# Backward units of a bidirectional recurrence on the off-diagonal quarters of TensorE, their operands loaded twice, and expert weights in three places

## The chip, the cores and the metric

The kernel runs on one core of one Trainium2 chip. The time is that of one execution on the device, in microseconds (us); it is the median of three runs, and one more execution was profiled. All data are 32-bit floats.

## The reference, cut to what matters

One encoder layer on 1024 tokens of 1024 columns: a mixer of three head groups (neighbourhood attention, an RWKV-7 recurrence in both directions, attention into a memory), then a mixture of 16 experts with two per token.

```python
def wkv7_scan(r, w, k, v, kk, a, reverse):
    ...
    def step(state, inp):
        r_t, w_t, k_t, v_t, kk_t, a_t = inp
        sa = jnp.einsum('bhvk,bhk->bhv', state, -kk_t)
        state = (state * w_t[:, :, None, :]
                 + sa[..., None] * (kk_t * a_t)[:, :, None, :]
                 + v_t[..., None] * k_t[:, :, None, :])
        return state, jnp.einsum('bhvk,bhk->bhv', state, r_t)
...
x = x + concat(NA, RWKV, MEM) @ w_out
h = rms_norm(x)
for e in experts:
    out = (silu(h[toks_e] @ w_gate[e]) * (h[toks_e] @ w_up[e])) @ w_down[e] * weight
    y = y.at[toks_e].add(out)
```

The recurrence has 4 heads of 64 and two directions. Gate and up are 1024x512 per expert, down is 512x1024: 2 MB each, 6 MB an expert.

## The kernel before, in words

Stages follow one another, each a block with a barrier: projection, attention (with inverses for the recurrence in its shadow), the recurrence (`scan`, 533 to 662 us), the tail of the recurrence and the output projection with the router (to 834), the experts.

**Recurrence.** The 1024 tokens are 16 chunks of 64. A step i treats chunk i forward and chunk 15 - i backward. Four units run side by side: `UNITS` is direction d by pair of heads p, and a unit holds two heads, one on partitions 0 to 63, the other on 64 to 127. The 128x128 array of TensorE takes a 64x64 product as one quarter of itself: the rows of the operands pick the quarter's row, the partitions of the output its column. In the kernel before each head reads and writes its own half, so the products use two quarters, those of the diagonal.

A unit's step is a chain between engines. TensorE makes the products of the unit's four factors (`products`, lines 1218 and 1222; the latter multiply by `fold` and turn two factors), VectorE masks them into `lm` (line 1285, semaphore `masked`). Then W from state and values (lines 1236, 1238), copied by ScalarE (`w_out`, line 1376); FIRST, the inverse times W (line 1247), copied by ScalarE (`first_out`); LOW (line 1255), added by VectorE (`low_out`, line 1334); U (line 1263), copied by ScalarE (`u_out`); STATE and Y (lines 1272, 1275), taken by VectorE (`s_out`, `y_out`, lines 1342 to 1347). W of the next step needs `s_out` and `y_out`. TensorE's order is written by hand: the products of step i + 1 are made one unit at a time, after W, FIRST, LOW and U of step i. VectorE's order in a step: from step 9 on statistics of finished chunks (lines 1292 to 1313), masks 0 and 1, the four `low_out`, masks 2 and 3, the four `s_out` and `y_out`. TensorE carries out a 32-bit product as two instructions, so the counts of the trace are twice those of the code.

SP loads, per step, two transfers of products (`load_products`, line 1128, three places), eight of inverses (line 1137, four places) and two pieces of `w_out` or of the input x (lines 1185, 1188), each behind waits on `y_sum`, `u_sum`, `low_sum`. GpSimd does nothing in this block.

**Experts.** Expert e: turn its 128 gathered rows (line 1996), gate (line 2026), up (line 2034), down of the expert before (line 2014), each weight 2 MB from HBM. Gate, up and down weights have two places each (`s.wg`, `s.wu`, `s.wd`). SP loads all of them (line 1821), in the order gate, up, down, each behind the wait that its place is free (`gated`, `upped`, `downed`). Rows beyond 128 of an expert go through overflow blocks of 64 rows, in a loop of 8 rounds of 4 nested conditions (`overflow`, `TURN`); five blocks run with this data (lines 2053 to 2081). GpSimd gathers and scatters the rows by indirect transfers (lines 1828, 1916, 1922; in overflow blocks 1940, 1975, 1983), 127 transfers in this block, all of which pass its queue in order. At the end of each block of the program an engine drains (`DRAIN`) before the barrier.

Of the kernel before, what the change touches and what calls it, by code (L numbers as in the profile page):

```python
# [21 lines left out]
I32 = mybir.dt.int32  # L22
# [3 lines left out]
ds = bass.ds  # L26

P = 128
# [5 lines left out]
HD = 64  # L34
# [17 lines left out]
TURN = 4  # L52
# [80 lines left out]
UNITS = [(d, p) for d in range(2) for p in range(RW_PAIRS)]  # L133
# [63 lines left out]
def projection(nc, s):  # L197
# [6 lines left out]
    with ExitStack() as c:  # L204
# [337 lines left out]
        def _(act):  # L542
# [12 lines left out]
            def exponents(d, p):  # L555
                n = 2 * d + p
# [4 lines left out]
                act.activation(s.ec[:, n, :], chunks(cum[d])[:, :, CHUNK - 1], ACT.Exp, scale=-DECAY).then_inc(exped_part, 1)  # L561
# [561 lines left out]

def load_products(sp, s, i):

    for d in range(2):
        src = bass.AP(s.p_dram.tensor, (2 * d * NCH + step_chunk(i, d)) * P * 4 * CHUNK, [[4 * CHUNK, P], [NCH * P * 4 * CHUNK, 2], [1, 4 * CHUNK]])
        sp.dma_start(s.units[i % 3][:, 2 * d:2 * d + 2, :, :].rearrange("p n f t -> p n (f t)"), src).then_inc(s.unit_in[i % 3], 16)


def load_inverses(sp, s, i):

    for q, (h, half) in enumerate(HALVES):
        for d in range(2):
            matrix = ((d * 2 + h) * NCH + step_chunk(i, d)) * 2 + half
            src = bass.AP(s.t_dram.tensor, matrix * SIDE * SIDE, [[SIDE, SIDE], [P * SIDE * SIDE, 2], [1, SIDE]])
            sp.dma_start(s.ring[q * SIDE:(q + 1) * SIDE, i % 4, 2 * d:2 * d + 2, half * SIDE:(half + 1) * SIDE], src).then_inc(s.ring_in[i % 4], 16)
# [5 lines left out]
def scan(nc, s):  # L1143
# [6 lines left out]
    with ExitStack() as c:  # L1150
# [13 lines left out]
        st, stp = (t.rearrange("p (n v) -> p n v", n=NU) for t in (st, stp))  # L1164
        sq = s.sq = sq.rearrange("p (b a n v) -> p b a n v", b=2, a=2, n=RW_PAIRS)
# [15 lines left out]
        def _(sp):  # L1181
            def load_piece(n):
                k, half = n // 2, slice(n % 2 * 512, n % 2 * 512 + 512)
                if k < KD:
                    sp.dma_start(s.w_out[:, k, half], s.inp["w_out"][k * P:(k + 1) * P, half]).then_inc(s.w_out_in, 16)
                else:
                    t = k - KD
                    sp.dma_start(s.x1[:, t, half], s.inp["x"][t * P:(t + 1) * P, half]).then_inc(s.x1_in[t // 2], 16)

            def load_pieces(i):  # L1190
                load_piece(2 * (i - 2))
                if i >= 3:
                    sp.wait_ge(low_sum, NU * (i - 1))
                load_piece(2 * (i - 2) + 1)

            for i in range(2, NCH):
# [6 lines left out]
                load_pieces(i)  # L1203
            for i in range(NCH, NCH + 2):
                sp.wait_ge(y_sum, NU * (i - 2))
                load_pieces(i)

        @block.tensor
        def _(pe):
            def products(i, n):  # L1210
                if n == 0:
                    pe.wait_ge(s.unit_in[i % 3], 32 * (i // 3 + 1))
                f = s.units[i % 3]
                if i:
                    pe.wait_ge(masked, (i - 1) * NU + n + 1)
                for m in range(2):
                    for p0, p1 in HEADS:
                        pe.matmul(ps[p0:p1, n, 0, m * P:(m + 1) * P].rearrange("p (f t) -> p f t", f=2), f[p0:p1, n, 2 + m, :], f[p0:p1, n, 0:2, :],  # L1218
                                  start=True, stop=True)
                for m in range(2):  # L1220
                    for p0, p1 in HEADS:
                        mm = pe.matmul(ps[p0:p1, n, 0, 2 * P + m * HD:2 * P + (m + 1) * HD], f[p0:p1, n, 2 + m, :], s.fold[p0:p1, :], start=True, stop=True)  # L1222
                mm.then_inc(prods, 1)

            for n in range(NU):
                products(0, n)
            for i in range(NCH):
                f, t_inv, b = s.units[i % 3], s.ring[:, i % 4], i % 2
                for n, (d, p) in enumerate(UNITS):
                    at, ch = i * NU + n, step_chunk(i, d)  # L1230
                    pe.wait_ge(masked, at + 1)
                    pe.wait_ge(s_out, at + 1)
# [1125 lines left out]
```

## Time and profile before

| | |
|---|---|
| three runs | 1296.57, 1297.59, 1298.43 us |
| median | 1297.59 us |
| profiled execution | 1299.76 us, span 1298.0 us |
| mean granted TensorE clock | 0.964 |
| busy: TensorE, weight loads, VectorE, ScalarE, GpSimd | 1184.6, 663.9, 549.3, 308.0, 201.4 us |
| instructions of TensorE | 9806 products, 9806 weight loads |
| moved by DMA | 240 MB, mean 185 GB/s |
| recurrence | 533 to 662 us |
| fixed experts | 834 to 1192 us |
| overflow blocks | 1195 to 1279 us, last write 1283 |

The span is the time between the first and the last record of the profile. PE is TensorE, PEld its weight loads, DVE VectorE, ACT ScalarE, POOL GpSimd, SP SyncE; a q behind a name is its sequencer, where DMA issues and drains are. Ends of matmuls are modelled, so the pace of a stream is read from its starts. "x64" merges that many instructions. What stands in brackets is idle time before and what ended it; "issue" is a wait for nothing that the profile shows.

### The profile page before, as it was taken

What the parts mean: (1) busy time and instruction counts of PE and PEld (TensorE: products, weight loads), DVE (VectorE), ACT (ScalarE), POOL (GpSimd) and SP (SyncE); (2) the same over time, 40 slices, a digit from 0 to 9 for tenths busy, and PEclk for the clock granted to TensorE, in tenths of its full rate; (3) what the DMA queues carried; (4) which work ended last, traced back from release to release, by engine and by line L of the source; (5) the groups of instructions that cost most, each with busy time, mean ns of one, the idle gap of its engine ahead of it and who ended that gap; (6) DMA issues with size and microseconds to landing.
All of it is one profiled execution on the core that took longest, in us unless ns stands there. A gap on an engine that the chain in (4) does not pass through costs nothing. (4 is left out here: it accounts for less than half of the span.)

```text
span 1298.0 us, 24045 instructions
## 1 busy us (share of the span) xinstructions
PE 1184.6 (91%) x9806; PEld 663.9 (51%) x9806; DVE 549.3 (42%) x1308; ACT 308.0 (24%) x788; POOL 201.4 (16%) x248
## 2 busy tenths in 40 slices
PE   6999999999998888999999999299999999998783
PEld 5534444444444666899964556144444444444442
DVE  4358355999692554555744344211211111111010
ACT  5153117222303666433421222000000000000000
POOL 0201310300001233000000011301012333321121
PEclk9989999999998999999999998599999999999987
DMA  8411531312204623255515514338989898989990
GB/s 312 107 27 47 175 76 44 135 59 98 49 33 124 147 84 105 56 146 143 144 43 216 209 65 154 122 147 324 381 331 383 326 382 335 381 322 389 402 351 25
DMA packets 110885, 240.00 MB, mean 185 GB/s; under 512 B 36533, under 2 KB 71813, under 8 KB 105401
## 3 DMA queue, kind: packets, MB, share of 16 engines
q1 hardware_dynamic: 94168, 190.15, 41.3%
q0 software_dynamic: 16608, 48.33, 10.8%
q8 instruction: 77, 1.26, 0.4%
q14 instruction: 32, 0.25, 0.1%
HBM read 208.89 MB, written 36.10 MB: 189 GB/s over the span
## 5 line engine op out<-in xcount | busy, mean ns | idle before, releaser
L501 PE MATMUL pj_ps<-hT,pj_w 128*128 128x512 f32 x576 | 254.0, 597 | 0.0
L501 PEld LDWEIGHTS pj_ps<-hT,pj_w 128*128 128x128 f32 x576 | 108.3, 191 | 136.0 <-issue 135.4
L1395 PE MATMUL ps_out<-w_out,mixT 128*128 128x512 f32 x256 | 112.3, 594 | 2.1 <-PEq L2274 1.8
L2014 PE MATMUL ex_py<-wd,ex_hT 128*128 128x512 f32 x256 | 112.6, 593 | 1.0 <-DVE proj L2140 1.0
L2171 DVE TENSOR_TENSOR ex_hid<-ex_pu,ex_sg 128x512 f32<-128x512 f32 x16 | 11.1, 692 | 206.1 <-PE ex_pu L2034 206.1
L2098 ACT ACTIVATE ex_sg<-ex_pg 128x512 f32<-128x512 f32 x16 | 9.6, 597 | 318.4 <-PE ex_pg L2026 318.4
L711 DVE RECIPROCAL mixT<-mixT 128x1024 f32<-128x1024 f32 (+1 forms) x11 | 68.9, 6262 | 24.1 <-ACT mixT L631 19.2
L1395 PEld LDWEIGHTS ps_out<-w_out,mixT 128*128 128x128 f32 x256 | 47.9, 190 | 59.5 <-issue 59.4
L2014 PEld LDWEIGHTS ex_py<-wd,ex_hT 128*128 128x128 f32 x256 | 47.5, 190 | 55.3 <-issue 54.0
L1580 POOL DMA_INDIRECT slot_tokens<-op_entry,op_slot x16 | 15.6, 972 | 292.3 <-DVE op_slot L1708 288.6
L2140 DVE SCALAR_TENSOR_TENSOR proj<-ex_py,idx,proj 128x1024 f32<-128x1024 f32 x16 | 20.5, 1284 | 92.5 <-PE ex_py L2014 92.5
L2026 PE MATMUL ex_pg<-proj 128*128 128x512 f32 x128 | 58.3, 610 | 1.3 <-DVE proj L2133 1.3
L2026 PE MATMUL ex_pg<-mixT,proj 128*128 128x512 f32 x128 | 56.3, 593 | 1.3 <-DVE proj L2133 1.3
L2034 PE MATMUL ex_pu<-mixT,proj 128*128 128x512 f32 x128 | 56.3, 592 | 0.0
L2034 PE MATMUL ex_pu<-proj 128*128 128x512 f32 x128 | 56.3, 592 | 0.0
L505 PE MATMUL pj_ps<-proj,hT 128*128 128x512 f32 x128 | 55.5, 594 | 0.0
L1922 POOL DMA_INDIRECT out<-proj,idx x16 | 16.4, 1022 | 245.6 <-DVE proj L2140 245.6
L1285 DVE TENSOR_TENSOR wd<-sc_ps,cst 128x384 f32<-128x384 f32 x64 | 35.6, 557 | 34.9 <-PE sc_ps L1222 33.7
L1218 PE MATMUL sc_ps<-proj 64*64 64x128 f32 x512 | 41.5, 270 | 1.5 <-PEq L1177 1.0
L2026 PEld LDWEIGHTS ex_pg<-proj 128*128 128x128 f32 x128 | 25.0, 197 | 33.1 <-issue 31.3
L2026 PEld LDWEIGHTS ex_pg<-mixT,proj 128*128 128x128 f32 x128 | 24.2, 190 | 31.7 <-issue 30.1
L505 PEld LDWEIGHTS pj_ps<-proj,hT 128*128 128x128 f32 x128 | 24.2, 190 | 30.5 <-issue 30.5
(318 smaller groups left out, 1974.9 us busy)
## 6 DMA issues: line engine op xcount, KB each, us to landing
wd<-in_moe_w_down SPq DMA_DIRECT2D x21, 2048.0 KB, 9.6
proj<-in_moe_w_gate SPq DMA_DIRECT2D x11, 2048.0 KB, 14.7
proj<-in_moe_w_up SPq DMA_DIRECT2D x11, 2048.0 KB, 20.3
mixT<-in_moe_w_gate SPq DMA_DIRECT2D x10, 2048.0 KB, 15.4
mixT<-in_moe_w_up SPq DMA_DIRECT2D x10, 2048.0 KB
pj_w<-in_w_in SPq DMA_DIRECT2D x18, 512.0 KB, 4.0
products<-pj_unit POOLq DMA_DIRECT2D x4, 2048.0 KB, 10.1
proj<-products SPq DMA_DIRECT2D x32, 256.0 KB, 3.6
```

What stands on the lines that cost most here:

```text
L501: mm = pe.matmul(ps[:, t % 2, half, :], w_tile(t)[:, n, :], s.hT[:, n, half * 512:(half + 1) * 512], start=(n == 0), stop=(n == KD - 1))
L505: mm = pe.matmul(ps[:, t % 2, half, :], s.hT[:, n, b * P:(b + 1) * P], w_v[:, n, :], start=(n == 0), stop=(n == KD - 1))
L711: then(dve.reciprocal(std[:, 0:ln], std[:, 0:ln]))
L1218: pe.matmul(ps[p0:p1, n, 0, m * P:(m + 1) * P].rearrange("p (f t) -> p f t", f=2), f[p0:p1, n, 2 + m, :], f[p0:p1, n, 0:2, :], start=True, ...
L1285: dve.tensor_tensor(lm[:, i % 2, n, :, :].rearrange("p f c -> p (f c)"), ps[:, n, 0, 0:6 * HD], s.l_mask[UNITS[n][0]], ALU.mult).then_inc( ...
L1395: mm = pe.matmul(s.ps_out[:, t % 2, half * 512:(half + 1) * 512], s.mixT[:, k, t * P:(t + 1) * P], s.w_out[:, k, half * 512:(half + 1) * 5 ...
L1580: pool.indirect_dma_start(out=s.tok_dram, out_offset=bass.IndirectOffsetOnAxis(ap=slot[:, k, t:t + 1], axis=0), in_=entry[:, t, k, :], in_ ...
L1922: pool.indirect_dma_start(out=rows, out_offset=bass.IndirectOffsetOnAxis(ap=s.idx[:, e, ROW_WRITE:ROW_WRITE + 1], axis=0), in_=y[:, e % 2, ...
L2014: mm = pe.matmul(py[:, half, :], hT[:, j, :], wd[e % 2][:, j, half * 512:(half + 1) * 512], start=(j == 0), stop=(j == KF - 1))
L2026: mm = pe.matmul(pg[:, :], xT[:, u, j, :], wg[u][:, j, :], start=(j == 0), stop=(j == KD - 1))
L2034: mm = pe.matmul(pu[:, :], xT[:, u, j, :], wu[u][:, j, :], start=(j == 0), stop=(j == KD - 1))
L2140: dve.scalar_tensor_tensor(out=y[:, e % 2, :], in0=py[:, :, :].rearrange("p a n -> p (a n)"), scalar=weight[:, e:e + 1], in1=acc[:, e % 2, ...
```

## The change

Recurrence: `UNITS` is ordered by pair, so that units 0 and 1 are forward and backward of pair 0. Backward units read one half and write the other in W, FIRST, LOW and U; their inverses are stored in the half that this needs; from i = 2 on their factors are loaded once more with the halves exchanged (`load_crossed`, two places), and the products read that copy. STATE and Y are as before. TensorE's order puts products and turns of a pair after W, the products of the other pair after FIRST, its turns after LOW. SP keeps products and inverses; GpSimd loads the exchanged copies and the pieces of `w_out` and x.

Experts: three places for gate and up, the third where the sum x + mixer stood, so SP waits once for `out_in`; SP loads gate and up alone. ScalarE issues the down loads. The overflow loop has 6 rounds of 6.

```diff
-TURN = 4
+TURN = 6
+TURNS = -(-NOV // TURN)
+GU_SETS = 3
...
-UNITS = [(d, p) for d in range(2) for p in range(RW_PAIRS)]
+UNITS = [(d, p) for p in range(RW_PAIRS) for d in range(2)]
...
+def opposite(p0, d):
+    return (p0, p0 + HD) if d == 0 else (HD - p0, P - p0)
...
+def load_crossed(pool, s, i):
+    for p0, p1 in HEADS:
+        src = bass.AP(s.p_dram.tensor, ((2 * NCH + step_chunk(i, 1)) * P + HD - p0) * 4 * CHUNK, [[4 * CHUNK, HD], [NCH * P * 4 * CHUNK, 2], [1, 4 * CHUNK]])
+        pool.dma_start(s.crossed[p0:p1, i % 2, :, :, :].rearrange("p n f t -> p n (f t)"), src).then_inc(s.crossed_in[i % 2], 16)
...
+            for i in range(2, NCH + 2):
+                if i >= 3:
+                    pool.wait_ge(y_sum, NU * (i - 2))
+                if i < NCH:
+                    load_crossed(pool, s, i)
+                load_piece(2 * (i - 2))
+                if i >= 3:
+                    pool.wait_ge(low_sum, NU * min(i - 1, NCH))
+                load_piece(2 * (i - 2) + 1)
...
+            def factors(i, n):
+                d, p = UNITS[n]
+                crossed = d == 1 and i >= 2
+                f = s.crossed[:, i % 2, p, :, :] if crossed else s.units[i % 3][:, n, :, :]
+                return f, [(p0, opposite(p0, crossed)) for p0, p1 in HEADS]
...
                     for p0, p1 in HEADS:
-                        mm = pe.matmul(ps[p0:p1, n, 1, FIRST:FIRST + HD], t_inv[p0:p1, n, :], wu[p0:p1, n, 0, :], start=True, stop=True)
+                        o0, o1 = opposite(p0, d)
+                        mm = pe.matmul(ps[o0:o1, n, 1, FIRST:FIRST + HD], t_inv[p0:p1, n, :], wu[p0:p1, n, 0, :], start=True, stop=True)
...
         def _(sp):
+            sp.wait_ge(s.out_in, 16 * TT)
             for e in range(2, NE):
-                for load, used in zip(expert_loads(s, EXPERTS[e], e % 2), (gated, upped, downed)):
-                    sp.wait_ge(used, e - 1)
+                for load, used in zip(expert_loads(s, EXPERTS[e], e % GU_SETS, e % 2)[0:2], (gated, upped)):
+                    if e >= GU_SETS:
+                        sp.wait_ge(used, e - GU_SETS + 1)
                     load(sp)
...
             for e in range(NE):
+                if e >= 2:
+                    act.wait_ge(downed, e - 1)
+                    expert_loads(s, EXPERTS[e], e % GU_SETS, e % 2)[2](act)
                 act.wait_ge(gated, e + 1)
...
-            def block_of_rows(b, i, turn):
-                u = turn % 2
+            def block_of_rows(b, i, third, turn):
+                e = act.value_load(s.blk[0:1, ds(b, 1)], min_val=0, max_val=NE - 1)
+                expert_loads(s, e, (NE + turn) % GU_SETS, turn % 2)[2](act)
```

TensorE in the recurrence, from the first products of the next step on, before (`sc_ps` is the accumulator, `proj` holds factors and inverses, `wd` holds `lm`, the state and the copies, `cst` the fold):

```order
L1218 MATMUL sc_ps<-proj 64x128 [waits sc_masked,unit_in0]
L1218 MATMUL sc_ps<-proj 64x128 x3
L1222 MATMUL sc_ps<-cst,proj 64x64 x4
L1247 MATMUL sc_ps<-wd,proj 64x64 [waits sc_w_out,ring_in0]
L1247 MATMUL sc_ps<-wd,proj 64x64
...
L1218 MATMUL sc_ps<-proj 64x128 [waits sc_masked]
L1218 MATMUL sc_ps<-proj 64x128 x3
L1222 MATMUL sc_ps<-cst,proj 64x64 x4
L1255 MATMUL sc_ps<-wd 64x64 [waits sc_first_out]
L1255 MATMUL sc_ps<-wd 64x64
```

and now:

```order
L1244 MATMUL sc_ps<-proj 64x128 [waits sc_masked,crossed_in0,unit_in2]
L1244 MATMUL sc_ps<-proj 64x128 x3
L1244 MATMUL sc_ps<-wd 64x128 [waits sc_masked]
L1244 MATMUL sc_ps<-wd 64x128 x3
L1252 MATMUL sc_ps<-cst,proj 64x64 x4
L1252 MATMUL sc_ps<-cst,wd 64x64 x4
L1286 MATMUL sc_ps<-wd,proj 64x64 [waits sc_w_out,ring_in3]
L1286 MATMUL sc_ps<-wd,proj 64x64
...
L1244 MATMUL sc_ps<-proj 64x128 [waits sc_masked]
L1244 MATMUL sc_ps<-proj 64x128 x3
L1244 MATMUL sc_ps<-wd 64x128 [waits sc_masked]
L1244 MATMUL sc_ps<-wd 64x128 x3
```

Where one unit's products (before: line 1218, then its turns, line 1222) stood ahead of FIRST, two units' stand now (lines 1244, 1252), the second reading the exchanged copy in `wd`; ahead of LOW are two units' products without their turns.

SP in the recurrence before, one step:

```order
L1128 DMA proj<-products 128x2x256 [waits sc_y_sum]
L1128 DMA proj<-products 128x2x256
L1137 DMA proj<-inverses 32x2x32 [waits sc_u_sum]
L1137 DMA proj<-inverses 32x2x32 x7
L1188 DMA proj<-in_x 128x512
L1188 DMA proj<-in_x 128x512 [waits sc_low_sum]
```

and GpSimd now, one step:

```order
L1141 DMA wd<-products 64x2x256 [waits sc_y_sum]
L1141 DMA wd<-products 64x2x256
L1210 DMA w_out<-in_w_out 128x512
L1210 DMA w_out<-in_w_out 128x512 [waits sc_low_sum]
```

The two pieces have left SP, and GpSimd's step is two copies, the first behind `y_sum`, and the two pieces.

SP in the experts before (the names in the waits are those of semaphores whose numbers are used again; each wait is for the place):

```order
L1821 DMA proj<-in_moe_w_gate 128x4096 [waits pj_rows_in0]
L1821 DMA proj<-in_moe_w_up 128x4096 [waits pj_t_stored]
L1821 DMA wd<-in_moe_w_down 128x4x1024 [waits pj_unit_ready]
L1821 DMA mixT<-in_moe_w_gate 128x4096 [waits pj_rows_in0]
L1821 DMA mixT<-in_moe_w_up 128x4096 [waits pj_t_stored]
L1821 DMA wd<-in_moe_w_down 128x4x1024 [waits pj_unit_ready]
```

and now:

```order
L1860 DMA proj<-in_moe_w_gate 128x4096 [waits out_in]
L1860 DMA proj<-in_moe_w_up 128x4096
L1860 DMA proj<-in_moe_w_gate 128x4096 [waits pj_a_stored]
L1860 DMA proj<-in_moe_w_up 128x4096 [waits pj_a_out]
L1860 DMA mixT<-in_moe_w_gate 128x4096 [waits pj_a_stored]
L1860 DMA mixT<-in_moe_w_up 128x4096 [waits pj_a_out]
```

The down loads are gone from SP's queue; the first gate and up of the loop wait for `out_in` alone.

## Rows read from the trace of the kernel before

**Rows 1.** Windows: stretch, length, busy PE PEld DVE ACT POOL, PEclk, DMA share, GB/s.

```profile
533.50:661.50 128.00, 122.39 (x3578) 120.52 (x3580) 80.23 (x291) 49.09 (x270) 0.00 (x0) 1.00 0.47 134
...
837.00:1192.00 355.00, 352.18 (x952) 165.34 (x952) 54.68 (x64) 17.48 (x32) 81.92 (x113) 0.99 0.85 332
```

**Rows 2.** Timeline, one step: start us, us, engine, line, operation, tiles.

```profile
608.48 0.31 PE L1236 MATMUL sc_ps<-wd,proj 64*64 64x64 f32 x4
...
609.52 0.63 PE L1218 MATMUL sc_ps<-proj 64*64 64x128 f32 x8
...
609.96 0.43 PE L1222 MATMUL sc_ps<-cst,proj 64*64 64x64 f32 x8
...
610.20 0.66 PE L1247 MATMUL sc_ps<-wd,proj 64*64 64x64 f32 x16
...
613.61 0.31 PE L1272 MATMUL sc_ps<-wd 64*64 64x64 f32 x4
...
615.94 0.31 PE L1236 MATMUL sc_ps<-wd,proj 64*64 64x64 f32 x4
```

**Rows 3.** Timeline of TensorE in the projection, lines 425 and 435.

```profile
173.62 1.16 PE L425 MATMUL pj_ps_g<-pj_unit 64*64 64x64 f32 x64
...
208.00 1.10 PE L435 MATMUL pj_ps_g<-cst,proj 64*64 64x64 f32 x32
```

**Rows 4.** Timeline of VectorE, masks and `low_out`; TensorE's W at 632.48.

```profile
610.43 0.56 DVE L1285 TENSOR_TENSOR wd<-sc_ps,cst 128x384 f32<-128x384 f32 x1 [0.32 <-PE sc_ps L1222]
...
627.09 0.56 DVE L1285 TENSOR_TENSOR wd<-sc_ps,cst 128x384 f32<-128x384 f32 x1 [0.31 <-PE sc_ps L1222]
...
627.57 0.61 DVE L1334 TENSOR_TENSOR wd<-sc_ps,wd 128x64 f32<-128x64 f32 x4
...
632.48 0.22 PE L1236 MATMUL sc_ps<-wd,proj 64*64 64x64 f32 x1
...
634.84 0.55 DVE L1285 TENSOR_TENSOR wd<-sc_ps,cst 128x384 f32<-128x384 f32 x1
```

**Rows 5.** Timeline of the last step: VectorE's `low_out`, TensorE's STATE.

```profile
658.41 0.34 DVE L1334 TENSOR_TENSOR wd<-sc_ps,wd 128x64 f32<-128x64 f32 x2
...
659.38 0.28 PE L1272 MATMUL sc_ps<-wd 64*64 64x64 f32 x4
```

**Rows 6.** Timeline of TensorE, first products of W in steps 0 and 15.

```profile
536.24 0.31 PE L1236 MATMUL sc_ps<-wd,proj 64*64 64x64 f32 x4
...
656.09 0.22 PE L1236 MATMUL sc_ps<-wd,proj 64*64 64x64 f32 x1
```

**Rows 7.** Timeline: a stall; DMA queues, 533 to 660: packets, MB, share.

```profile
574.84 0.21 PE L1272 MATMUL sc_ps<-wd 64*64 64x64 f32 x1 [1.28 <-issue]
...
q8 instruction: 28, 0.46, 1.6%
```

**Rows 8.** Lines 1837 and 1150: engine, operation, ns min/median/max, start.

```profile
L1837 POOLq DRAIN  x1: 10432/10432/10432, 1287.4 to 1287.4; - x1
...
L1150 DVEq DRAIN  x1: 446/446/446, 661.9 to 661.9; - x1
```

**Rows 9.** Timeline of SP's DMA issues in one step.

```profile
601.24 0.89 SPq L1128 DMA_DIRECT2D proj<-products  x2
...
602.18 4.46 SPq L1137 DMA_DIRECT2D proj<-inverses  x8
```

**Rows 10.** Timeline of the overflow blocks: GpSimd's gather, TensorE's gates.

```profile
1207.71 1.00 POOL L1975 DMA_INDIRECT proj<-out,ex_idx_u  x1 [12.21 <-issue]
...
1217.14 5.26 PE L2060 MATMUL ex_pg<-mixT,ex_xoT 128*64 128x256 f32 x32 [3.45 <-DVE ex_xoT L2189]
...
1266.78 3.67 PE L2060 MATMUL ex_pg<-proj,ex_xoT 128*64 128x256 f32 x32 [1.05 <-DVE ex_xoT L2189]
```

**Rows 11.** DMA issues of GpSimd: tiles, count, KB each, us to landing.

```profile
products<-pj_unit POOLq DMA_DIRECT2D x4, 2048.0 KB, 10.1
...
bias<-in_neg_fill POOLq DMA_DIRECT2D x4, 192.0 KB, 3.4
```

More of the change, by code:

```diff
@@ L1202, in _, with load_piece @@
                 load_inverses(sp, s, i)
[L1203 to L1206, printed above, removed]
+        @block.gpsimd
+        def _(pool):
+            def load_piece(n):
+                k, half = n // 2, slice(n % 2 * 512, n % 2 * 512 + 512)
+                if k < KD:
+                    pool.dma_start(s.w_out[:, k, half], s.inp["w_out"][k * P:(k + 1) * P, half]).then_inc(s.w_out_in, 16)
+                else:
+                    t = k - KD
+                    pool.dma_start(s.x1[:, t, half], s.inp["x"][t * P:(t + 1) * P, half]).then_inc(s.x1_in[t // 2], 16)
+            for i in range(2, NCH + 2):
[7 more added lines that the diff above has]
+                load_piece(2 * (i - 2) + 1)
@@ new lines, in turn_factors @@
+            def turn_factors(i, p):
+                for n in (2 * p, 2 * p + 1):
+                    f, sides = factors(i, n)
+                    for m in range(2):
+                        for p0, (o0, o1) in sides:
+                            mm = pe.matmul(ps[o0:o1, n, 0, 2 * P + m * HD:2 * P + (m + 1) * HD], f[p0:p0 + HD, 2 + m, :], s.fold[p0:p0 + HD, :], start=True, stop=True)
+                    mm.then_inc(prods, 1)
+            for p in range(RW_PAIRS):
+                products(0, p)
+                turn_factors(0, p)
@@ L1250, in _ @@
                     products(i + 1, 1)
-                for n in range(NU):
+                for n, (d, p) in enumerate(UNITS):
                     at = i * NU + n
@@ L1254, in _ @@
                     for p0, p1 in HEADS:
-                        mm = pe.matmul(ps[p0:p1, n, 1, LOW:LOW + HD], lm[p0:p1, b, n, 0, :], wu[p0:p1, n, 1, :], start=True, stop=True)
+                        o0, o1 = opposite(p0, d)
+                        mm = pe.matmul(ps[o0:o1, n, 1, LOW:LOW + HD], lm[p0:p1, b, n, 0, :], wu[p0:p1, n, 1, :], start=True, stop=True)
                     mm.then_inc(low_sum, 1)
                 if i + 1 < NCH:
-                    products(i + 1, 2)
-                for n in range(NU):
+                    turn_factors(i + 1, 1)
+                for n, (d, p) in enumerate(UNITS):
                     at = i * NU + n
@@ L1971, in _, with rest @@
                 pool.wait_ge(s.row_written[g], 16 * NE // NG)
-            def rest(b, i, turn):
+            def rest(b, i, third, turn):
                 u = turn % 2
@@ L2046, in _ @@
             pe.wait_ge(summed, NE)
-            def block_of_rows(b, i, turn):
-                u = turn % 2
+            def block_of_rows(b, i, third, turn):
+                u, g = turn % 2, (NE + turn) % GU_SETS
+                fixed = len(range(g, NE, GU_SETS))
                 pe.wait_ge(xo_in[u], i * 16 + 16)
```

143 lines of the change are left out of this document (68 added, 75 removed).

## Prediction

> **What bounds the kernel now.** I read the windows of two late stages first, then the timeline of TensorE over one step of the recurrence, then what the other engines do in such a step, then the waits and queues around it, and last the blocks of overflow rows. In the recurrence (533.5 to 661.5) TensorE is busy 122.4 of 128.0 us while the DMA engines carry 47% of their time; in the sixteen fixed experts (837 to 1192) it is busy 352.2 of 355 us, with them at 85% [rows 1]. Both stages are TensorE's. Only in the overflow blocks behind them does it wait (last part of the change, below).
>
> One step of the recurrence takes 7.46 us, from the first product of W at 608.48 to the next at 615.94 [rows 2]. W takes 1.04 us, one unit's products and turns 0.68 (609.52 to 610.20), STATE and Y 2.33 (613.61 to 615.94). The step has four such product pieces, and FIRST, LOW and U have 16 instructions each. At the pace at which STATE and Y issue 80 instructions in 2.33 us (29.1 ns each) 16 take 0.47. 1.04 + 4 x 0.68 + 3 x 0.47 + 2.33 = 7.50: the step is TensorE's own work, end to end.
>
> Could that work be denser? The trace already has both layouts, in the projection. L425 sends each head's rows to both halves of the output in turn, so all four 64x64 quarters of the array work: 64 instructions in 1.16 us. L435 uses the two diagonal quarters: 32 in 1.10 us [rows 3]. Taking off the 0.22 us of the last one: 0.94/63 = 14.9 ns against 0.88/31 = 28.4 ns. The off-diagonal layout doubles the rate, and today's recurrence runs at the diagonal one. [...]
>
> **The change, recurrence.** Backward units now use the off-diagonal quarters for W, FIRST, LOW, U, and from step 2's data on for the products, but not for STATE and Y, which stay diagonal. So TensorE's sum falls, and something else sets the step. I follow it from W's first product:
>
> - W still ends at 1.04, because its last unit waits for the step's last `y_out`. No gain.
> - Two units' products and turns take the time of one, 0.68. The first mask now starts 0.91 us after the products begin (609.52 to 610.43) [rows 2, 4], so at 1.95.
> - VectorE makes masks 0 and 1 before the first `low_out`, at 0.48 each (627.09 to 627.57) [rows 4]: `low_out` of unit 0 at 2.91.
> - From that `low_out` through U and its copy to STATE takes 0.97 where no product lies between (658.41 to 659.38, the last step) [rows 5]: STATE at 3.88.
> - STATE and Y 2.33: the step ends at 6.21. TensorE's own sum (products alone 0.44, 609.52 to 609.96) would be 1.04 + 0.68 + 0.23 + 0.44 + 0.23 + 0.23 + 0.23 + 2.33 = 5.41, so VectorE's two masks and the hand-overs are late next.
>
> That saves 1.25 us in steps 1 to 10, 12.5. In steps 11 to 14 VectorE does all its statistics first and its first mask can't start before 2.36 (632.48 to 634.84) [rows 4]: 6.62, saving 0.84 x 4 = 3.4. Step 0 makes its products for step 1 on the diagonal still and saves perhaps 0.5; step 15 has no products and none to save. Sum 16.4 us.
>
> Two costs come back. The fifteen steps took 656.09 - 536.24 = 119.85 us [rows 6] where 15 x 7.46 = 111.9: 8.0 us are stalls such as the 1.28 us before 574.84, which end by nothing in the program ("issue") [rows 7]. There are eight of 0.3 us or more. The instruction queue moved 28 packets in that stretch; the stretch has 3578 matmuls and 3580 weight loads [rows 1], 7158/28 = 256 to a packet, 0.57 of a step, and a late one starves TensorE. 0.57 of a step shrinks from 4.26 to 3.55 us, so each late packet is felt by 0.71 us more: 8 x 0.71 = 5.7 us. The floor is 0 (steps that now idle between hand-overs absorb it), the ceiling 28 x 0.71 = 19.9. I take 5.7, by the stalls that exist. [...]
>
> Second, GpSimd now issues 28 copies and 32 weight or input pieces there. At the end of a block it drains: 10.43 us after the 127 transfers of the experts' block, with nothing under way [rows 8], 0.082 each. Sixty give 4.9 us. Its last piece waits for the last LOW (about 658.9, half a microsecond after the first `low_out` of rows 5), takes 0.6 to issue, and so the block ends near 664.4 instead of 662.4, where VectorE's drain ends it now (661.9 + 0.45) [rows 8]. Cost 2.0; if the drain overlaps nothing but work after the barrier, 0; if it starts only when the last piece has landed (some 3.4 us), 5.
>
> SP keeps two product loads (0.89) and eight inverses (4.46), 5.4 us in a step of 6.2 [rows 9]; the pieces leave it. Its issue is hidden, but would set the step if TensorE went below 5.5. The copies go through GpSimd: 4 issues, 1 us each at most, hidden. Net for the recurrence: 16.4 - 5.7 - 2.0 = **8.7 us**.
>
> **The change, experts.** The fixed experts are TensorE's: three places instead of two take nothing off the path there, and down loads issued by ScalarE stand behind a wait (`downed`) that is over just before ScalarE's next Silu is wanted. Zero, with TensorE's 352 of 355 us as cover. What moves is when the overflow blocks' weights travel. Today SP asks for gate and up of a block only after the down weights before it, so they pile up at the end; GpSimd's last scatter holds it 12.21 us, and block 0's gather is issued only at 1207.71 [rows 10]. VectorE waits for it and copies block 1's rows late: gate of block 1 finds 3.45 us idle and runs 5.26 us, against 1.05 idle and 3.67 in block 4 [rows 10]. Now gate and up of blocks 0 and 1 have travelled and block 2's is nearly there, so the scatter and that gather meet a light queue: 2.4 + 1.6 = 4.0 us. But blocks 3's and 4's weights then follow at once with a down load between, 6 MB per 14 us, and the next gather is as late as today or later; I give back 1.0. **3.0 us**, between -2 and +8 (all three late gathers mended).
>
> Sum: 11.7 us. The profiled execution took 1299.76 us (span 1298.0, 1.76 around it), 2.17 above the median of the runs. 1297.59 - 11.7 = **1285.9**, said as 1286.
>
> **Rivals.**
>
> 1. *Instruction fetch sets the step.* Every packet is late: 19.9 instead of 5.7. For: stalls exist at today's rate. Against: 20 of 28 packets cause none. Then 16.4 - 19.9 - 2.0 + 3.0 = -2.5: 1300.1. Chance 0.08.
> 2. *The quarters don't overlap across units*: the forward unit's pairs and then the backward unit's run one after the other. TensorE's sum is then 7.5 again: 0 - 2.0 + 3.0, 1296.6. Rows 3 are against it, since L425 mixes all four; but it alternates by single product, the recurrence by unit. [...] Chance 0.05 for none, 0.15 for strict order.
> 3. *Slower: the copies come late.* A step's products now also wait for two transfers of GpSimd, issued when the step two before has ended. They must land within 6.21 + 1.04 = 7.25 us, issue of up to 2 x 0.95 included. GpSimd's transfers land in 3.4 us at 192 KB on an idle queue and 10.1 at 2 MB [rows 11]; these are 128 KB beside SP's. Below 5.3 they cost nothing; from 6.6 on the step is longer than 7.46 and the recurrence slower than before. At 10.1 a step takes 10.1 + 1.9 - 1.04 = 11.0, times 14: +49 us. I put 0.08 on a landing that late, with 1305 as its centre.
> 4. *The change doesn't reach the overflow blocks* (gathers as late as today): the experts give 0, 1289. This is inside the forecast's own range.
>
> **How the numbers follow.** Forecast, with its neighbours in strict order and rival 4: 0.79. Its own range comes from the bounds: fetch 0 and experts +8 give 1297.6 - 16.4 + 2.0 - 8 = 1275; fetch 10, drain 5 and experts 0 give 1296. Rival 1 has 0.08, rival 2 without overlap 0.05, rival 3 0.08. The range 1273 to 1298 leaves out rival 3 and most of rival 1. A measurement of this kernel tells about 0.2%, 2.6 us, from no change. Nearly all of the 0.79 counts as faster, rival 2 and a good half of rival 1 as the same, the rest as slower: faster 0.78, the same 0.11, slower 0.11.
>
> **What would show it.** In the changed profile: the starts of W 6.1 to 6.3 us apart in undisturbed steps and 6.6 from step 11; TensorE idle before U and before STATE, released by VectorE's `low_out` and ScalarE's `u_out`; the turns (64 columns) near 15 ns an instruction; "issue" stalls above 8 us in sum; GpSimd's drain of the recurrence near 5 us, ending after VectorE's; gate of block 1 with near 1 us of idle before it and 3.7 us long, that of block 2 still late. The prediction is wrong in its core if the step stays above 7 us, or if it is below 5.8 (then masks are not what holds it), and in its second part if block 1's gate still runs above 5 us.

## The result and the profile after

The changed kernel takes 1298.91 us (median of 42 runs), the kernel before 1296.18 (median of 42 runs taken with them): a ratio of 1.0024, 95% interval 1.0013 to 1.0036, so some 3 us slower. Forecast were 1286 us and a gain of 11.7. The time lies outside the range of 1273 to 1298, and the sign is wrong.

The profiled execution of the change took 1296.89 us (span 1295.1). Read at the barriers, against the profile before, with what the profiles of the experiments have in the last column. The two profiled executions don't stand at the same place among their runs: the one before (1299.76) lies 3.6 us above its median, the one after 2.0 below, so the stages add up to a gain of 2.8 where the runs have a loss:

| stage | before | after | |
|---|---|---|---|
| projection | 403.9 | 399.4 | same code; 399 to 404 in the profiles of the experiments |
| attention | 129.2 | 130.3 | 125 to 131 there |
| recurrence, with its drains | 129.5 | 136.1 | 129.5 here, 125.5 to 127.1 for the same recurrence in four other profiles |
| tail, output projection, router | 171.2 | 172.4 | |
| experts, with GpSimd's drain | 464.0 | 456.8 | |

So the recurrence lost 6.6 us against this profile, 9 to 10.6 against the four others, and the experts gained 7.2. The two stages in the windows of [rows 1]:

```profile
533.50:661.50 128.00, 102.14 (x3468) 96.09 (x3469) 74.19 (x284) 49.63 (x268) 32.83 (x56) 0.95 0.58 156
837.00:1192.00 355.00, 349.80 (x948) 164.99 (x949) 55.50 (x64) 18.76 (x33) 84.06 (x115) 0.99 0.93 348
```

TensorE is busy 102 of 128 us in the recurrence now, where it was 122; DMA share and GB/s are up (0.47 to 0.58, 134 to 156), and the granted clock is no longer 1.00 throughout.

One step shows that the change does what it says. The timeline of step 1, the only one behind step 0 with no stall in it (TensorE's W, VectorE's masks and `low_out`, TensorE's first STATE, the next W):

```profile
540.07 0.27 PE L1270 MATMUL sc_ps<-wd,proj 64*64 64x64 f32 x2
...
542.10 1.02 DVE L1324 TENSOR_TENSOR wd<-sc_ps,cst 128x384 f32<-128x384 f32 x2 [1.30 <-PE sc_ps L1252]
...
543.03 0.61 DVE L1373 TENSOR_TENSOR wd<-sc_ps,wd 128x64 f32<-128x64 f32 x4
...
543.96 0.33 PE L1311 MATMUL sc_ps<-wd 64*64 64x64 f32 x4
...
546.24 0.27 PE L1270 MATMUL sc_ps<-wd,proj 64*64 64x64 f32 x2
```

From W's first product: mask 0 at 2.03 (forecast 1.95), `low_out` at 2.96 (2.91), STATE at 3.89 (3.88), the step over at 6.17 (6.21). But the fifteen steps from the first W (532.68) to that of the last step (656.60) took 123.92 us, 8.26 each. The forecast for them was 119.85 - 16.4 + 5.7 = 109.2, and by the prediction's own sign (a step above 7 us) it is wrong in its core. What fills the steps, in the timeline of TensorE:

```profile
548.43 0.27 PE L1270 MATMUL sc_ps<-wd,proj 64*64 64x64 f32 x2 [1.08 <-issue]
...
554.42 0.37 PE L1311 MATMUL sc_ps<-proj,wd 64*64 64x64 f32 x3 [2.72 <-issue]
...
573.45 0.21 PE L1311 MATMUL sc_ps<-wd 64*64 64x64 f32 x1 [1.28 <-issue]
...
588.29 0.29 PE L1304 MATMUL sc_ps<-wd,proj 64*64 64x64 f32 x5 [2.04 <-issue]
...
607.60 0.21 PE L1314 MATMUL sc_ps<-wd,proj 64*64 64x64 f32 x1 [1.81 <-issue]
```

They are the "issue" stalls of [rows 7], more of them and longer, and in different lines: no place in the program owns them. Windows from the end of one stall to the start of another show what does (columns as in [rows 1]):

```profile
564.83:571.98 7.15, 6.88 (x253) 6.58 (x253) 4.63 (x18) 2.84 (x16) 2.36 (x4) 1.00 0.69 185
573.43:576.78 3.35, 3.08 (x125) 2.97 (x125) 1.22 (x4) 1.88 (x11) 1.80 (x3) 1.00 0.47 127
579.17:586.10 6.93, 6.78 (x253) 6.37 (x253) 4.55 (x19) 2.82 (x16) 2.48 (x5) 1.00 0.53 145
588.27:595.20 6.93, 6.66 (x253) 6.48 (x253) 4.14 (x16) 3.18 (x18) 2.36 (x4) 1.00 0.55 148
```

Matmuls and weight loads together are 506, 250, 506 and 506; with the six semaphore instructions of TensorE that the trace has in each of these stretches they are 512, 256, 512 and 512 (the fifteen steps have 6720 matmuls and loads and 89 semaphore instructions). Counted like this, 16 stalls of the change stand at the same remainder by 256, and each ends 1.3 to 1.8 us behind the end of a packet of queue 8, an instruction queue by the profile; its packets have 16 KB, 0.43 MB in 26 over the fifteen steps, and exactly one starts between two places of that remainder. From this I read that a packet of queue 8 holds 256 instructions of TensorE, and that TensorE stalls when it has used one up and the next is not there; the trace shows the counts and the times, not what a packet holds. A place of that remainder is called a border. From here on a stall is a gap of 0.2 us or more between two starts at a border. The change has 16 of them, 25.7 us in sum, the kernel before 9 and 7.6 us.

A second loss follows some of them (windows of 4 us around the longest stall, 551.48 to 554.42):

```profile
549.00:553.00 4.00, 2.70 (x111) 2.54 (x103) 2.47 (x8) 1.59 (x11) 0.56 (x1) 1.00 1.09 272
553.00:557.00 4.00, 2.58 (x49) 2.58 (x50) 0.77 (x4) 0.35 (x1) 0.00 (x0) 0.58 0.11 30
557.00:561.00 4.00, 4.00 (x115) 3.88 (x115) 0.98 (x6) 1.27 (x7) 1.80 (x3) 0.57 0.27 79
561.00:565.00 4.00, 3.12 (x113) 2.96 (x106) 2.89 (x10) 1.53 (x9) 0.56 (x1) 1.00 1.01 260
```

Behind 2.94 us without a matmul the granted clock is 0.58 and 0.57 for 8 us, and TensorE starts 115 matmuls in 4 us, where a step's 224 in 6.17 us are 145. It happens again at 597 to 601 (0.62) and 609 to 613 (0.67), behind stalls of 1.99 and 1.81 us. The length of the stall alone doesn't decide it: behind those of 2.23 us (to 579.19) and 2.04 us (to 588.29) the clock stays at 1.00, and so it does in rec_late, one of the experiments below, behind a longer one:

```profile
554.23 0.27 PE L1301 MATMUL sc_ps<-proj,wd 64*64 64x64 f32 x3 [2.99 <-issue]
...
554.00:558.00 4.00, 3.52 (x126) 3.41 (x125) 1.66 (x8) 1.42 (x7) 1.04 (x2) 1.00 0.06 8
```

What does decide it is open.

The rest of the profile after, below, belongs to the drain and to the experts.

### The profile page after: what moved, and what is told of

It is laid out like the page before. It is cut to its first block and busy times, and to the rows that moved or that the text cites. A ratio compares the mean times of both kernels' runs of the same rounds, so it can differ in the third digit from the quotient of the medians.

```text
span 1295.1 us, 24067 instructions
## 1 busy us (share of the span) xinstructions
PE 1162.6 (90%) x9806; PEld 642.9 (50%) x9806; DVE 546.2 (42%) x1308; ACT 309.4 (24%) x789; POOL 237.2 (18%) x308
## 3 DMA queue, kind: packets, MB, share of 16 engines
q8 instruction: 79, 1.29, 0.4%
## 5 line engine op out<-in xcount | busy, mean ns | idle before, releaser
L2216 DVE TENSOR_TENSOR ex_hid<-ex_pu,ex_sg 128x512 f32<-128x512 f32 x16 | 11.1, 691 | 206.7 <-PE ex_pu L2074 206.7
L2066 PE MATMUL ex_pg<-proj 128*128 128x512 f32 x176 | 80.1, 609 | 1.3 <-DVE proj L2178 1.3
L2074 PE MATMUL ex_pu<-proj 128*128 128x512 f32 x176 | 77.3, 592 | 0.0
L1962 POOL DMA_INDIRECT out<-proj,idx x16 | 16.4, 1027 | 243.3 <-DVE proj L2185 243.3
L2066 PEld LDWEIGHTS ex_pg<-proj 128*128 128x128 f32 x176 | 34.3, 196 | 45.0 <-issue 43.3
L2074 PEld LDWEIGHTS ex_pu<-proj 128*128 128x128 f32 x176 | 32.7, 190 | 37.3 <-issue 37.3
L1324 DVE TENSOR_TENSOR wd<-sc_ps,cst 128x384 f32<-128x384 f32 x64 | 32.6, 549 | 18.5 <-PE sc_ps L1252 18.4
L1074 DVE CUSTOM_DVE_ANT_0 at_ssb<-at_ps_s,at_table 128x253 f32<-128x253 f32 (+1 forms) x64 | 24.0, 408 | 34.6 <-issue 34.6
L1114 ACT ACTIVATE at_pr<-at_ssb,at_nm 128x253 f32<-128x253 f32 (+1 forms) x64 | 31.4, 492 | 22.7 <-DVE at_nm L1074 15.4
L2066 PE MATMUL ex_pg<-mixT,proj 128*128 128x512 f32 x80 | 35.3, 593 | 1.3 <-DVE proj L2178 1.3
```

Of the source, the lines that this page charges most:

```text
L1074: dve.tensor_tensor_reduce(ssb[R][:, k % 2, 0:n], ps_s[:, k % 2, R, 0:n], table, -1.0, 3.0e38, ALU.add, ALU.min, nm[:, k % 2, R:R + 1]).th ...
L1114: act.activation(pr(x, R)[:, x % 3, 0:n], ssb[R][:, x % 2, 0:n], ACT.Exp, bias=nm[:, x % 2, R:R + 1], scale=-1.0, accum_out=rs[:, x % 3, R ...
L1324: dve.tensor_tensor(lm[:, i % 2, n, :, :].rearrange("p f c -> p (f c)"), ps[:, n, 0, 0:6 * HD], s.l_mask[UNITS[n][0]], ALU.mult).then_inc( ...
L1962: pool.indirect_dma_start(out=rows, out_offset=bass.IndirectOffsetOnAxis(ap=s.idx[:, e, ROW_WRITE:ROW_WRITE + 1], axis=0), in_=y[:, e % 2, ...
L2066: mm = pe.matmul(pg[:, :], xT[:, u, j, :], wg[g][:, j, :], start=(j == 0), stop=(j == KD - 1))
L2074: mm = pe.matmul(pu[:, :], xT[:, u, j, :], wu[g][:, j, :], start=(j == 0), stop=(j == KD - 1))
```

## The experiments

Fourteen kernels. Theory F said at first that the instruction supply has a fixed rate which the faster recurrence runs into; theory C that the change's added traffic makes the fetches late. Later names: P (it is GpSimd's queue), B (it is the bytes), S (the supply sets the step whatever the instructions do), D (data come late). "rec" kernels carry the change's recurrence and the experts of before. This table is read from their traces: the time from the first W to that of the last step, the stalls at packet borders in it, what is left per step without them, and the time per 256 instructions (matmuls and loads alone, of which fifteen steps of 448 are 26.25 packets; where stalls are few it is what TensorE asks for, not what the supply could give). A stall is counted whole, also where TensorE would have waited for another engine anyway; the rest of such a step comes out short (5.51 us in one of rec_quiet, 6.17 in one without a stall).

| kernel | traffic, GB/s | 15 steps, us | stalls | their sum, us | rest per step, us | us per 256 |
|---|---|---|---|---|---|---|
| before | 135 | 119.85 | 9 | 7.6 | 7.48 | 4.57 |
| before_pool | 138 | 117.38 | 7 | 5.4 | 7.47 | 4.47 |
| before_quiet | 4 | 112.00 | 0 | 0.0 | 7.47 | 4.27 |
| the change | 160 | 123.92 | 16 | 25.7 | 6.55 | 4.72 |
| rec_only | 158 | 126.00 | 18 | 26.0 | 6.67 | 4.80 |
| rec_nocopy | 137 | 118.10 | 12 | 9.2 | 7.26 | 4.50 |
| rec_act | 164 | 119.47 | 17 | 20.3 | 6.61 | 4.55 |
| rec_late | 103 | 117.57 | 17 | 23.3 | 6.28 | 4.48 |
| quiet_prod | 74 | 106.96 | 15 | 14.5 | 6.16 | 4.07 |
| quiet_inv | 17 | 100.49 | 13 | 8.8 | 6.11 | 3.83 |
| rec_quiet | 8 | 103.06 | 15 | 10.9 | 6.14 | 3.93 |
| rec_fewer | 180 | 110.16 | 14 | 24.6 | 5.71 | 4.90 |

The recurrence of before was in four more profiles (experts_only, experts_t12, before_t6, experts_spdown): 115.9 to 117.6 us, stalls 3.8 to 5.3. The profile shown ahead of the prediction had the most; a single profile settles a sum of stalls to some 2 us.

**experts_only and rec_only: which half.** Each takes one half of the change's diff. Ratios, here and below, are those to the kernel before in runs taken together, and the us are worked out from them; by medians experts_only has -8.0 us and rec_only +11.1 (six runs).

> The change's experts part on the recurrence of the kernel before. The profile of the change has the experts' block, its drain included, 7.2 us shorter than before (456.8 against 464.0 us), and the recurrence with its neighbours longer. Theory F (TensorE cannot be fed with instructions faster than some 4.5 us per 256) and theory C (instruction fetch is slowed by the added traffic) both say that the loss lies in the recurrence: this kernel should be 5 to 8 us faster than before. If it gains under 3 us, the shorter experts' block was the profiled execution's luck or comes from the recurrence.

Measured: 0.9953 (0.9933 to 0.9974), 6.1 us faster.

> The change's recurrence part with the experts of before. Both theories: slower by 8 to 10 us (block 6.7 us longer, the one after it 1.1, the one ahead 1.0), ratio about 1.007. TensorE stalls by nothing in the program after nearly every packet of 256 instructions, 25 to 35 us in sum between the first and the last step, and the step is near 8 us.

Measured: 1.0103 (1.0075 to 1.0131), 13.3 us slower, more than expected; 26.0 us of stalls. The halves add up to 1.0056, and the whole has 1.0024; with intervals of 0.0028, 0.0020 and 0.0012 either side that is no contradiction. The loss is the recurrence's.

**rec_nocopy: the layout without the traffic.**

```diff
-                crossed = d == 1 and i >= 2
+                crossed = False
-        def _(pool):
...
+                load_products(sp, s, i)
...
+                load_inverses(sp, s, i)
+                load_pieces(i)
```

> The change's recurrence part without its added traffic: no exchanged copies, all products on the diagonal, the pieces of w_out and x back on SP, GpSimd idle. W, FIRST, LOW and U stay off the diagonal for backward units. TensorE's own sum is then about 6.1 to 6.5 us a step. Theory F: the step is still 7.4 to 7.9 us, set by 448 instructions at 4.3 to 4.5 us per 256, with stalls behind most packets; the kernel is within 2 us of before (no drain of GpSimd). Theory C: fetches are as rarely late as before (8 of 28), the step is 6.5 to 7.0 and the kernel 6 to 12 us faster than before.

Measured: 0.9993 (0.9973 to 1.0013). By time theory F; by the stalls neither. They are 12 and 9.2 us, so F's "stalls behind most packets" is wrong; but the rest of the step is 7.26 us and not 6.5 (7.12 in a step without a stall), because I had counted TensorE's sum too low. The run tells that the layout with all products on the diagonal is worth nothing, and little on the cause.

**rec_quiet and before_quiet: no loads.** Factors, copies and inverses of steps 0 and 1 serve all steps.

```diff
-                f = s.crossed[:, i % 2, p, :, :] if crossed else s.units[i % 3][:, n, :, :]
+                f = s.crossed[:, i % 2, p, :, :] if crossed else s.units[i % 2][:, n, :, :]
...
-                f, t_inv, b = s.units[i % 3], s.ring[:, i % 4], i % 2
+                f, t_inv, b = s.units[i % 2], s.ring[:, i % 2], i % 2
```

> The change's recurrence with hardly any DMA in it: factors, exchanged copies and inverses of steps 0 and 1 are used in all 16 steps and nothing is loaded after the first microseconds; the pieces of w_out and x are loaded after the last step (some 15 us of the time before the next block, not to be counted). It leaves out the loads, so y is not the reference's. Theory F: the stalls behind the packets stay, the step is 7.2 to 7.9 us. Theory C: the stalls vanish and the step is the 6.2 us of the prediction.

> The kernel before with hardly any DMA in the recurrence: factors and inverses of steps 0 and 1 serve all steps, the pieces come after the last step (leaves out these loads; y is not the reference's). If traffic makes fetches late, stalls are 0 to 3 us in sum and the fifteen steps take 112 to 115 us; if the fetch is late by itself, 6 to 9 us as before.

The windows of the steps, first of rec_quiet, then of before_quiet:

```profile
533.20:636.40 103.20, 91.77 (x3373) 86.55 (x3370) 71.67 (x271) 46.99 (x252) 0.40 (x1) 1.00 0.03 8
```

```profile
537.80:649.90 112.10, 112.10 (x3371) 111.87 (x3368) 74.89 (x271) 45.50 (x252) 0.00 (x0) 1.00 0.02 4
```

The same matmuls to within two records. Before_quiet has no stall at all: 112.00 us, 15 x 7.47, to the tenth what the prediction called undisturbed. So in the kernel before the traffic makes fetches late. Rec_quiet, with an idle DMA, still has 15 stalls, one of them here:

```profile
571.95 0.27 PE L1278 MATMUL sc_ps<-wd 64*64 64x64 f32 x1 [1.38 <-issue]
```

Both theories hold a part. With hardly any traffic a packet of the changed recurrence takes 3.8 to 3.9 us on average (rec_quiet, quiet_inv). The kernel before asks for one every 4.27 us and, left alone, never waits; the changed recurrence asks every 6.14 x 256/448 = 3.51 us and waits 10.9 us. With traffic the average rises to 4.5 to 4.8, and the change's stalls are 25.7. Each of these is one profile of one execution.

The packets of queue 8 tell where the time goes. Between one border and the next exactly one of them starts, in the kernel before, the change, before_quiet and rec_quiet alike, and it takes 1.1 to 1.2 us on average whatever the loads. What differs is how long behind the border it starts: 0.46 us on average in before_quiet, 1.29 in rec_quiet, 1.44 in quiet_prod, 1.83 in rec_late, 1.90 in the change. TensorE crosses the next border 2.2 us behind that start at the earliest. So a fetch is late because it begins late, and loads make it begin later; but before_quiet and rec_quiet differ with nearly the same idle DMA, and why is not shown.

**before_pool, rec_act, rec_late: whose traffic.** The pieces by GpSimd in the kernel before; copies and pieces by ScalarE after its `u_out`; the pieces behind the last step.

```diff
+                if i + 3 < NCH:
+                    load_crossed(act, s, i + 3)
+                load_piece(2 * i)
+                load_piece(2 * i + 1)
                 statistics(i)
```

> The kernel before with one thing changed: the 32 pieces of w_out and x are issued by GpSimd at the moments that the change has, not by SP. No exchanged copies, all on the diagonal: same bytes as before. Theory P (it is GpSimd's software queue that makes instruction fetches late): stalls behind packets rise from the 7.6 us of before to 13 to 20 us, and the kernel is 7 to 13 us slower, 2 to 3 of it the drain of 32 transfers. Theory B (any added bytes do it, whoever issues them): stalls stay at 5 to 9 us and the kernel is 1 to 3 us slower by the drain alone.

> The change's recurrence part with the exchanged copies and the pieces issued by ScalarE after its u_out copies (hardware queue), GpSimd idle; experts as before. Theory P: stalls near the 10.9 us of the run without loads, 9 to 14 us; step without stalls 6.2 to 6.5; no drain: 8 to 14 us faster than before. Theory B: stalls 20 to 27 us as in the change, low clock behind the long ones, the kernel 3 us faster to 8 us slower than before. If ScalarE's issues delay w_out, the step without stalls rises instead, above 6.8.

> The change's recurrence part with the pieces of w_out and x taken out of the recurrence (loaded by SP after the last step, some 15 us not to be counted); GpSimd issues only the 26 exchanged copies. Theory P: stalls fall part of the way, to 15 to 20 us. Theory B, by bytes (134 to 163 GB/s in the recurrence without them about 100): stalls 11 to 14 us.

Measured: before_pool 1.0025 (1.0005 to 1.0045), stalls 5.4 us: theory B, and some 3 us slower (0.6 to 5.8), where it had 1 to 3 for the drain that now ends the block. Rec_act 1.0034 (1.0017 to 1.0052), stalls 20.3: without GpSimd most of the stalls stay, so P falls as the main cause, though the copies also start at another moment of the step there; of the 9 us against rec_only 5.7 are fewer stalls (20.3 for 26.0), and the drain, 2.2 in the change, is missing. Rec_late has 23.3 us of stalls at 103 GB/s, fewer bytes than the kernel before, so B as I had put it (mean rate) falls as well. What it keeps are the loads of factors and copies, 768 KB that start together with the step. Its granted clock is 1.00 throughout and its rest per step 6.28: the 6.55 of the change, at 0.94, holds about 0.3 us a step of low clock.

**quiet_inv and quiet_prod: which loads.** Rec_quiet with one kind of load back, into places that nothing reads.

```diff
+                    sp.wait_ge(s.unit_in[2], 32 * (i - 2))
+                load_products(sp, s, i, 2)
```

> rec_quiet (no loads used) plus the inverses' loads of every step, eight of 8 KB in rows of 128 bytes, into places that nothing reads. rec_quiet: stalls 10.9 us, 3.93 us per 256 instructions. If the many small rows are what makes the fetch late: stalls 17 to 23 us. If bytes are: under 13, since they are 64 KB a step.

> rec_quiet plus the loads of the four units' factors of every step, 2 x 256 KB, into a place that nothing reads. If the burst of bytes at the start of a step makes the fetch late: stalls 15 to 22 us; if the small rows of the inverses do: under 13.

Measured: the inverses' small rows add nothing (8.8 against 10.9, within what profiles vary). The factors, 512 KB a step, add 3.6 us, little more than the 2 us that profiles vary; 14.5 lies between the two expectations (under 13, 15 or more). Up to the 23.3 of rec_late it takes the copies' further 256 KB in the same burst, or all three loads together; that last step was not taken apart.

**rec_fewer: fewer instructions.** Two of Y's three products left out.

```diff
-                    for m, (left, right) in enumerate(((f[:, n, 1, :], st[:, n, :]), (lm[:, b, n, 1, :], wu[:, n, 3, :]), (lm[:, b, n, 3, :], vt[:, p, ch, :]))):
+                    for m, (left, right) in enumerate(((f[:, n, 1, :], st[:, n, :]),)):
```

> rec_only with two of Y's three products left out (16 of a step's 112 products, 64 of its 448 instructions; they share nothing with the loads, y is not the reference's). Theory S (supply: under this traffic 256 instructions of TensorE take 4.5 to 4.8 us from queue 8, whatever they do): 384 instructions a step give 6.75 to 7.2 us a step, where rec_only had 8.4 on average (supply 7.9 to 8.4); TensorE's share of the chain would allow 6.21 - 0.93 = 5.3 and stalls stay behind nearly every packet. Theory D (the loads land late, PE waits for data of the step): the step stays near 8.

Measured: 7.34 us a step, with 24.6 us of stalls in 22 packets. TensorE was spared about 0.9 us a step and the rest of the step fell to 5.71, but the time stayed near the rate of the supply, 4.90 us per 256. That is nearer to theory S than to D, which would have left it near 8, though S's 6.75 to 7.2 is missed too; the clock was low more often here than in any other of these kernels (0.91 on average over the fifteen steps).

**before_t6, experts_spdown, experts_t12: the experts' half taken apart.** `TURN` 6 alone in the kernel before; down loads back on SP; `TURN` 12.

```diff
+                sp.wait_ge(downed, e - 1)
+                loads[2](sp)
...
-                if e >= 2:
-                    act.wait_ge(downed, e - 1)
-                    expert_loads(s, EXPERTS[e], e % GU_SETS, e % 2)[2](act)
```

> The kernel before with the overflow loop in 6 rounds of 6 conditions, two weight places and SP's order as before. If the two saved rounds are 1.35 of the 6.1 us that the experts part gains: ratio 0.998 to 0.9995, and GpSimd's drain starts 2.4 us behind its last row of work rather than 3.7. If the rounds are more (each also delays the other engines in the blocks), 0.997 or lower.

> experts_only with the down loads back on SP, behind gate and up of the same expert or block and their wait for downed; three places for gate and up and 6 rounds stay. If the third place alone lets the overflow blocks' weights travel early: as experts_only, ratio 0.9945 to 0.9965. If it takes the down loads off SP's queue (each waits for the end of down two experts back and holds gate and up of the next behind it): 0.998 to 1.000, gate of blocks 1 and 2 idle for 3 us as in the kernel before.

> experts_only with three rounds of twelve conditions in the overflow loop rather than six of six. Five blocks run, so the work is the same and GpSimd, which goes through all rounds behind its last scatter, has two empty rounds rather than five: by the 1.35 us that two fewer rounds gave between the kernel before and the change, 2.0 us less than experts_only, ratio to before about 0.994. If the rounds overlap the last scatter's landing, no difference.

Measured: before_t6 1.0002 (0.9980 to 1.0024), inconclusive at this size. Experts_spdown 0.9976 (0.9958 to 0.9994), between its two expectations: 3.1 of the 6.1 us are there without ScalarE. The other 3.0 are not clear of noise against experts_only alone (3.0 +- 3.5), just clear against it and experts_t12 together, and the traces agree: from the turn of block 0 to the end of the last down product it takes 83.7 us before, 86.5 in before_t6 and 83.7 in experts_spdown, but 77.2, 78.7 and 81.2 in the three kernels whose ScalarE issues the down loads. Experts_t12 0.9947 (0.9927 to 0.9967), the fastest version, 0.0006 below experts_only and not told apart from it. GpSimd's drain starts 3.92 us behind the start of its last row of work in the kernel before, 3.27 in before_t6 and 1.93 in experts_t12, so an empty round costs about half a us. Gates of blocks 1 and 2 (timeline; line 2101 in the change, 2070 in experts_spdown), the change first:

```profile
1218.28 3.67 PE L2101 MATMUL ex_pg<-proj,ex_xoT 128*64 128x256 f32 x32 [0.79 <-DVE ex_xoT L2234]
...
1229.26 5.35 PE L2122 MATMUL ex_py<-wd,ex_hoT 128*64 128x512 f32 x16 [2.89 <-issue]
...
1236.60 3.67 PE L2101 MATMUL ex_pg<-proj,ex_xoT 128*64 128x256 f32 x32 [0.96 <-DVE ex_xoT L2234]
```

```profile
1205.91 5.05 PE L2070 MATMUL ex_pg<-proj,ex_xoT 128*64 128x256 f32 x32 [3.38 <-DVE ex_xoT L2198]
...
1223.59 6.44 PE L2070 MATMUL ex_pg<-proj,ex_xoT 128*64 128x256 f32 x32 [3.05 <-DVE ex_xoT L2198]
```

With the down loads on SP the gates find 3 us idle as in [rows 10] and take 5.05 and 6.44 us behind them in place of 3.67; with them on ScalarE both are mended, and one late down load (2.89 us, block 1) takes their place. In experts_only it is block 2's gate that waits, 5.05 us idle: the hole moves from run to run, but there is one where there were two.

## Why the prediction was wrong

**The step: right.** 6.17 measured for 6.21, each mark within 0.1 us; without loads the rest per step is 6.14. The saving was even larger, 18 to 20 us for 16.4 (15 x (7.47 - 6.14) = 20.0 by the rest per step, 18 by steps without a stall): step 0 saved 0.16 and not 0.5, but the 6.6 us forecast for steps 11 to 14 came in step 11 alone, and steps 12 and 13 of rec_quiet have 6.12 and 6.10. Rival 2 falls with it: two units' products and turns take 0.69 us in step 1 (541.17 to 541.86) for 0.68 forecast, and the step is 6.17, where no overlap would have given 7.5. No run shows the strict order of quarters to which the prediction gives 0.15; what the runs show in its place is this 0.69.

**The fetch: the term that failed.** "8 x 0.71 = 5.7 us. [...] I take 5.7, by the stalls that exist" supposes that the packets in time stay in time and only the late ones are felt more. Sixteen (the change) and eighteen (rec_only) of 26 were late. The term measured 18.1 us (25.7 - 7.6), near the ceiling of 19.9 that stood beside it. The argument against rival 1, "20 of 28 packets cause none", was no evidence: a packet that is in time for a step of 7.46 says nothing of one of 6.2. What does was in the same trace: 0.57 of a step of 6.21 is 3.54 us, and only four of the 27 spacings between the starts of queue 8's packets are shorter (3.33 at the least). Rival 1 is what happened, if 16 late packets may stand for its "every", and 0.08 was far too small a chance. That its price, 1300.1, lies near the 1298.91 measured is partly luck: its sum had the steps' saving and the experts' gain too small and nothing for the clock, and these errors offset one another.

That the fetch costs time is shown by every run here but before_quiet: 7 to 18 stalls at borders, 5.4 to 26.0 us in sum in the table, 3.8 to 5.3 in the four profiles beside it. That the supply slows under loads is measured too (3.93 us per 256 instructions in rec_quiet, 4.48 in rec_late), and with it the later starts of the packets (1.29 and 1.83 us behind the border); no run shows what holds them back.

**The clock: no term at all.** I named longer stalls and did not ask what they do to TensorE's clock. The step without stalls is 0.41 us longer than in rec_quiet and 0.27 longer than in rec_late, whose clock was full: 4 to 6 us in fifteen steps, by subtraction; no run has the stalls of the change at a full clock.

**The drain: right in size, wrong in the working.** Forecast 2.0. GpSimd's and VectorE's rows of the recurrence's block in the change:

```profile
L1164 POOLq DRAIN  x1: 5523/5523/5523, 660.0 to 660.0; - x1
...
L1164 DVEq DRAIN  x1: 448/448/448, 662.9 to 662.9; - x1
```

It ends at 665.6, VectorE's at 663.4: 2.2 us. But 32 transfers drain in 4.12 (before_pool) and 60 in 5.52, where 0.082 each would have been 2.6 and 4.9, and four copies alone drain in 3.85 (rec_quiet, just issued): the time is not in proportion to the count. What the rest of it is stays open. The drain has a second price. TensorE idles while it lasts, 3.97 us up to 666.83, where it was 1.77 up to 663.65 before, and at the start of the next block the clock is low, where it is full before (windows of the change, then of the kernel before):

```profile
667.00:669.00 2.00, 2.00 (x3) 0.96 (x4) 1.93 (x8) 0.63 (x2) 0.00 (x0) 0.50 0.04 8
...
664.00:666.00 2.00, 2.00 (x6) 0.88 (x5) 1.90 (x9) 0.79 (x3) 0.00 (x0) 1.00 0.03 8
```

That block takes 30.8 us for 29.4 (31.2 in rec_only). The copies were never late (they land in 3.1 to 5.7 us, against the 7.25 allowed): rival 3 didn't occur (its price of +49 us and its centre of 1305 don't fit together in any case).

**The recurrence in sum.** Forecast -8.7; rec_only has +13.3. Saved in steps some 20, against 18 more of stalls, 4 to 6 of clock, 2.2 of drain and 1.4 of low clock behind it: +6 to +8 by the profile of the change. The profile before had the most stalls of five, though. Against the four others the recurrence of rec_only (138.1 us) is 11 to 12.6 longer and the block behind it 1.8, and that is the 13.3.

**The experts: mechanism right, size half.** Forecast 3.0, measured 6.1. From the turn of block 0 to the end of the last down product before took 83.7 us (1195.39 to 1279.06) and the change 77.2 (1200.33 to 1277.53), so the gate of block 1 gave 4.3 us where [rows 10] promised 4.0, block 2's, which the prediction had left late, 5.1, and the late down load took 4.1 back. Block 2's gate in the kernel before:

```profile
1235.31 6.41 PE L2060 MATMUL ex_pg<-proj,ex_xoT 128*64 128x256 f32 x32 [3.33 <-DVE ex_xoT L2189]
```

The zero for down loads issued by ScalarE was the error: true of the fixed experts (361.6 us before, 362.2 after, from the barrier to the turn of block 0), but in the overflow blocks the down load held SP's queue behind its wait, and taking it out is worth some 3 us, as far as the runs can tell. Rival 4 is out.

## What to carry to other kernels

A dense stream of small matmuls has a limit that no engine row shows: here 256 instructions of TensorE cost 3.8 us on average at the best, and 4.5 to 4.9 beside loads. Before making such a stage denser, divide its instructions by 256, compare the new time per packet with the closest spacings of the instruction queue's packets, and if it is shorter than nearly all of them, expect most packets to be late, as 16 of 26 were here; fewer instructions or fewer loads beside them may then gain more than density (here 8.40 us a step in rec_only, 7.34 with a seventh of the instructions left out, 6.87 with hardly any loads). That some packets are late already, here nine, is a warning. A transfer's place in a queue can count more than its issue time: a load that stands there behind a wait holds everything behind it. Here the overflow blocks took 83.7 to 86.5 us with the down loads in SP's queue and 77.2 to 81.2 with them in ScalarE's.

## What the hardware showed that I had not expected

Instruction supply depends on other traffic: 3.93 us per 256 instructions with hardly any, 4.48 with 832 KB a step (factors, copies and inverses), and stalls of 26.0 us where GpSimd issues copies and pieces and still 20.3 where ScalarE does. What grows is the time until a packet starts, 1.29 to 1.83 us behind the border, and not the packet. And some stalls are paid twice: behind one of 2.94 us the granted clock was 0.58 and 0.57 in two windows of 4 us, behind another of 3 us it stayed at 1.00.
